# First token tile projected raw with its norm factor at the evacuation, and shuffled again later; masks loaded ahead of the shuffling

## The chip, the cores and the metric

The kernel runs on one core of one Trainium2 chip. The metric is the device time of one execution in microseconds; the time given for a kernel is the median of its runs. The profile is one execution, recorded by the hardware profiler, and its times count from the start of its span.

## What is computed

One layer of a hybrid encoder block over two batches, 512 prompt tokens and 1024 sample tokens, with D = 1024 channels. What matters here is its beginning:

```
h = rmsnorm(x) * norm_g                 # h = x * rsqrt(mean(x*x) + eps) * norm_g
proj = h @ w_in                         # 1024 -> 9216 columns
a_val, a_glu, z_a, q, k, v, z_b, g_logits = split(proj)
```

Behind it come a gated convolution branch (GLU, 31 taps, LayerNorm), neighbourhood attention over a grid of 64 columns with 16 heads, two output projections, sigmoid gates that merge them, a last projection, a residual add and a final RMSNorm. All is float32; a product is made of three TensorE passes over operands that are split in a high part and a low part (hi x hi, hi x lo, lo x hi).

## The kernel before

**Tokens.** The 1536 tokens are NT = 12 tiles of 128. Tile t is loaded into slot t % 8 of `xt`. `h` is wanted with channels on the partitions, as `xs[:, k, part, tokens]` for k = 0..7 and part = hi, lo. There are three ways to it:

- Tile 0: VectorE multiplies x by the token's norm factor `rstd` (`normalise(0)`, L1159), TensorE transposes it (`h_t(0)`), and ScalarE and VectorE write hi and lo, multiplying by the channel's gain `gcol` (L787, L1184).
- Tiles 1 to 4: `normalise(t)` multiplies by `rstd` and by the gain row `ngb` (L1164), `h_t(t)` transposes on TensorE (L1608), `h_hi` and `h_lo` split (L790, L1190). `ngb` is broadcast from HBM (L459); `normalise(1)` waits for it.
- Tiles 5 to 11 (`SHUFFLED` = 5), the shuffled path: `turn(t)` multiplies by `rstd` and `ngb` into `xn[t % 2]` in four pieces (L1175) and transposes blocks of 32 (L1178); SyncE (SP) writes `xn` to HBM scratch `x_d[t]` with four DMAs (L470), waits for these four to land, and reads the tile back into `xt` (L472). `h_hi(t)` on ScalarE waits for that read-back, `h_lo(t)` on VectorE for `h_hi(t)`.

**SP's queue.** `shuffle_x(t)` waits for `turn(t)`, issues four stores, waits for all of them and issues the read-back. Nothing behind it is issued meanwhile. The order before: x0, two weight pieces, x1, two weight pieces, `ngb`, x2 to x7, the pieces S_A and S_GLU (each 512 KB, eight lines of 512 bytes for each partition), x8, x9, then x10, shuffle 5, x11, shuffle 6, shuffle 7, the 1.5 MB of `masks` (L480), shuffles 8 to 11, six short parameter rows (L485), more weight pieces. The masks go to a place that overlaps the landing place of weight pieces 2 and 3, and so wait for `w_lo` 4, the end of their splitting.

**TensorE's order.** Three `warm` matmuls, eight transposes of the gain (`gcol`, L1673) with a `warm` behind every second and one at the end, `h_t(0)`, then `first_groups()`: token groups 0 and 1 (V columns) interleaved as weight pieces become ready (L1623), with `h_t(1)` behind the passes of pieces 0 to 2; then token groups 2 to 11 (L1588, 24 matmuls of 128x512 each), then G_A (columns of S_A over all 1536 tokens, L1570) and everything else. A token group waits for `x_lo` of its own tile, by halves.

**ScalarE's order.** In turn t of its loop: squares of a later tile (L775), `h_hi(t + 1)`, `take_v(t)`, which empties the PSUM bank of group t with the factor 0.5 (L803) and issues its store (L806). Behind the loop: `split_s(S_GLU)` (L744), `take_v(11)`, then the splits of two further pieces.

**VectorE's order.** In turn t: mean square of a later tile (L1150), `h_lo(t)`, `normalise(t + 1)` up to tile 4, `turn(t + 3)` from t = 2 on. Behind the loop the masks are cast (L1226).

**GpSimd** makes `rstd` (L667) and, ahead of `rstd` of tile 1, the low part of weight piece 0 (L664), for which it waits for `xn_ok` 2, the end of `normalise(0)`.

Of the kernel before, what the change touches and what calls it, by code (L numbers as in the profile page):

```python
# [29 lines left out]
P = 128  # L30
# [39 lines left out]
G_A = NT  # L70
# [101 lines left out]
def build(nc, x_prompt, x_sample, norm_g, w_in, b_gate, dw_w, dw_b, ln_g, ln_b, w_pw_a, rpb,  # L172
          w_o_b, w_out, final_g, masks, y_prompt, y_sample):
    with ExitStack() as ctx:
# [101 lines left out]
        rinv = small[:, 32:36]  # L276
        half = small[:, 36:37]
        rsf = small[:, 24:24 + NT]
        tail_sq = par[:, 1, 0:1]
# [10 lines left out]
        p_d = scratch("p_d", [4, 2 * P * 384])  # L290
        x_d = scratch("x_d", [NT, P, 4, 2 * P])
        tb_d = scratch("tb_d", [PAIRS, P, TOK])
# [14 lines left out]
        xp_ok, xr_ok, x_out, x_back = sem("xp_ok"), sem("xr_ok"), sem("x_out"), [sem(f"x_back{i}") for i in range(2)]  # L307
        x_hi, x_lo, x0_hi, x0_lo = sem("x_hi"), sem("x_lo"), sem("x0_hi"), sem("x0_lo")
        w_ld = [sem(f"w_ld{i}") for i in range(2)]
        w_ld2 = [sem(f"w_ld2{i}") for i in range(2)]  # L310
# [126 lines left out]
        def _(sp):  # L437
# [10 lines left out]
            def load_x(t):  # L448
                if t >= 8:
                    sp.wait_ge(ht_ps, 2 * (t - 8) + 2)  # L450
                sp.dma_start(xt[:, t % 8, :], tok_rows(x_prompt, x_sample, t)).then_inc(x_in[t % 8], 16)

# [6 lines left out]
            sp.dma_start(ngb, norm_g[0:1, :].to_broadcast([P, D])).then_inc(ng_in, 16)  # L459
            for t in range(2, 8):  # L460
                load_x(t)
            for s, c in ((S_A, C_A), (S_GLU, C_GLU)):
                piece_s(s, w_tile(w0, c * P))
            def shuffle_x(t):
# [8 lines left out]

            for t in range(8, NT):
                load_x(t)
                if t >= 10:
                    shuffle_x(t - 5)
            shuffle_x(7)
            sp.wait_ge(w_lo, 4)
            sp.dma_start(msk32, masks).then_inc(mask_in, 16)  # L480
            for t in range(8, NT):
                shuffle_x(t)
            for r, n, src in ((0, TAPS, dw_w[0]), (I_DWB, 1, dw_b[0:1, :]), (I_LNG, 1, ln_g[0:1, :]),
                              (I_LNB, 1, ln_b[0:1, :]), (I_BGA, 1, b_gate[0:1, 0:D]), (I_BGB, 1, b_gate[0:1, D:2 * D])):
                sp.dma_start(prow[r:r + n, :], src).then_inc(par_in, 16)  # L485
# [167 lines left out]
        def _(pool):  # L653
# [5 lines left out]
            for t in range(NT):  # L659
                if t == 1:  # L660

                    pool.wait_ge(w_hi, 1)
                    pool.wait_ge(xn_ok, 2)
                    nc.gpsimd.tensor_tensor(wt(0, 1), raw_of(0), wt(0, 0).bitcast(F32), ALU.subtract).then_inc(w_lo, 1)  # L664

                pool.wait_ge(ms_ok, t + 1)
                nc.gpsimd.tensor_tensor(rstd[:, t:t + 1], ssq[:, t:t + 1], half, ALU.pow).then_inc(rstd_ok, 1)  # L667
# [70 lines left out]
        def _(act):  # L738
# [39 lines left out]
            def h_hi(t, hf):  # L778
                if t >= SHUFFLED:
                    act.wait_ge(x_back[t % 2], 16 * ((t - SHUFFLED) // 2 + 1))  # L780
                else:
                    act.wait_ge(ht_ps, 2 * t + hf + 1)
                if t == 0:

                    act.wait_ge(gc_ok, 1)
                    for k in range(4 * hf, 4 * hf + 4):
                        nc.scalar.activation(xs[:, k, 0, 0:P], pH[k // 2][:, k % 2 * P:(k % 2 + 1) * P], ACT.Copy,  # L787
                                             scale=gcol[:, k:k + 1]).then_inc(x_hi if k % 4 == 3 else x0_hi, 1)
                    return
                nc.scalar.activation(split_of(xs[:, 4 * hf:4 * hf + 4, 0, t * P:(t + 1) * P]), h_of(t, hf),  # L790
                                     ACT.Copy).then_inc(x_hi, 1)

            def take_v(g):
# [6 lines left out]
                if NT <= g < NT + NCH:  # L800

                    act.wait_ge(u_ok, g - NT + 1)
                nc.scalar.activation(stage[:, g % 3, :], pg[b][:], ACT.Copy, scale=0.5).then_inc(g_out[b], 1)  # L803
                act.wait_ge(g_out[b], out)
# [51 lines left out]
            split_s(S_GLU)  # L856
            take_v(NT - 1)
            for s in range(S_V2, S_V2 + 2):
                split_s(s)
# [271 lines left out]
        def _(dve):  # L1131
# [21 lines left out]
            def normalise(t):  # L1153

                dve.wait_ge(rstd_ok, t + 1)
                if t == 0:
                    for hf in range(2):
                        x = xt[:, 0, chunk(hf)]
                        nc.vector.tensor_scalar(x, x, rstd[:, 0:1], None, ALU.mult).then_inc(xn_ok, 1)  # L1159
                    return  # L1160
                if t == 1:
# [4 lines left out]
            def turn(t):  # L1166

                dve.wait_ge(rstd_ok, t + 1)
                n = t - SHUFFLED
                after(dve, x_out, 64 * (n - 1))  # L1170
# [3 lines left out]
                for q in range(4):  # L1174
                    nc.vector.scalar_tensor_tensor(dst[:, :, q, :], src[:, :, q, :], rstd[:, t:t + 1], g[:, :, q, :], ALU.mult,  # L1175
                                                   ALU.mult).then_inc(xp_ok, 1)
# [3 lines left out]
            def h_lo(t, hf):  # L1180
                if t == 0:
                    for k in range(4 * hf, 4 * hf + 4):
# [4 lines left out]
                    return  # L1187
                dve.wait_ge(x_hi, 2 * t + hf + 1)
                rows = slice(4 * hf, 4 * hf + 4)
                nc.vector.tensor_tensor(split_of(xs[:, rows, 1, t * P:(t + 1) * P]), h_of(t, hf),  # L1190
                                        split_of(xs[:, rows, 0, t * P:(t + 1) * P].bitcast(F32)),
                                        ALU.subtract).then_inc(x_lo, 1)

            mean_square_x(0)
            normalise(0)
            dve.wait_ge(gc_ps, 1)
            nc.vector.tensor_copy(gcol, pS[0][:, 0:KT]).then_inc(gc_ok, 1)
            dve.wait_ge(gc_ok, 1)
            h_lo(0, 0)
            dve.wait_ge(w_lo, 1)  # L1200
            split_s(1)
            h_lo(0, 1)
            mean_square_x(1)
            normalise(1)
            split_s(2)
            split_s(3)
            for t in range(1, NT):
# [11 lines left out]
                if t == 2:  # L1219
                    mean_square_x(5)  # L1220
                if 2 <= t < NT - 3:
                    turn(t + 3)
                if t == 5:
                    split_s(4)
            dve.wait_ge(mask_in, 16)
            nc.vector.tensor_copy(mask, msk32).then_inc(mask_ok, 1)  # L1226

            dve.wait_ge(mask_ok, 1)
# [330 lines left out]
        def _(pe):  # L1559
# [36 lines left out]
            def h_t(t):  # L1596

                for hf in range(2):
                    pe.wait_ge(xn_ok, t + 2 if t else hf + 1)
                    if t == 1:  # L1600
# [71 lines left out]
            for k in range(KT):  # L1672
                mm = nc.tensor.transpose(pS[0][:, k:k + 1], grow[:, k * P:(k + 1) * P], ident[0:1, 0:1])  # L1673
                if k == KT - 1:
                    mm.then_inc(gc_ps, 1)
                if k % 2:
                    warm(1)
            warm(1)
            h_t(0)
            first_groups()  # L1680
            for t in range(2, NT):
# [168 lines left out]
```

## Time and profile before

| | us |
|---|---|
| median of 3 runs | 1742.33 |
| lowest, highest | 1741.95, 1744.92 |
| the profiled execution | 1742.66 |
| its span | 1740.8 |
| TensorE busy | 1727.8 (99%) |
| VectorE, ScalarE, GpSimd busy | 1159.6, 467.6, 203.8 |
| mean granted clock of TensorE | 0.997 |

The first 104 us are the stage that the diff touches: 87.0 us until G_A starts, and G_A behind it. A busy TensorE in this profile is not TensorE at its peak, since matmuls are pipelined and their ends are modelled. In a row of the timeline the brackets at the end tell how long the engine stood idle and what released it.

### The profile page before, as it was taken

The page shows a single profiled execution, that of the slowest core. Times are in us where ns is not written, and L with a number is a line of the kernel's source. Part 1 is how long each engine was busy: PE and PEld are TensorE (multiplying, and loading weights), DVE is VectorE, ACT ScalarE, POOL GpSimd, SP SyncE. Part 2 cuts the span into 40 slices and gives each one's busy share as a digit, 9 for nine tenths or more (in the row PEclk, how much of TensorE's full clock was granted, in tenths as well). Part 3 has the DMA queues.
Part 4 walks back from the last instruction along what each step waited for, and adds up shares of the span by engine and source line. Part 5 has one row for each costly group of instructions (what it writes and reads, how often), then busy time and mean ns, then how long its engine had stood idle before and what let it go on. Part 6 is the DMA issues. An engine that isn't in the chain of part 4 may idle for free.

```text
span 1740.8 us, 24644 instructions
## 1 busy us (share of the span) xinstructions
PE 1727.8 (99%) x8620; PEld 1409.8 (81%) x8620; DVE 1159.6 (67%) x1803; ACT 467.6 (27%) x931; POOL 203.8 (12%) x251
## 2 busy tenths in 40 slices
PE   9999999999999999999999999999999999999998
PEld 7788877888888888888888888888778888888886
DVE  6439354896689489669759948976985755335332
ACT  5321123222123222212222222221234344102222
POOL 1120011011011001101101110110110064000001
PEclk9999999999999999999999999999999999999999
DMA  8661335545435624634643453454458765643223
GB/s 304 215 107 49 100 92 132 165 139 158 127 84 153 167 65 135 170 93 114 176 131 81 148 150 103 114 163 120 110 166 291 258 202 171 199 133 109 73 91 127
DMA packets 299177, 247.56 MB, mean 142 GB/s; under 512 B 117815, under 2 KB 252999, under 8 KB 298988
## 3 DMA queue, kind: packets, MB, share of 16 engines
q1 hardware_dynamic: 246666, 153.04, 32.5%
q10 hardware_dynamic: 48578, 79.97, 13.3%
q0 software_dynamic: 3872, 13.75, 3.1%
q8 instruction: 37, 0.61, 0.1%
q14 instruction: 24, 0.20, 0.0%
HBM read 158.78 MB, written 87.90 MB: 142 GB/s over the span
## 4 chain that ended last, share of the span: by engine, by line
PE 95%; DMA 2%; DVE 1%; ACT 1%; issue 1%; SPq 0%; POOL 0%; ACTq 0%; POOLq 0%; DVEq 0%
PE pg L1570 75%; PE pg L1588 12%; PE pO L1743 4%; PE pS L1726 3%; DMA x_d<-work 1%; DVE xs L1143 1%; PE pS L1705 0%; PE pg L1615 0%; DMA m_d<-work 0%; PE pg L1623 0%; SPq L470 0%; DMA work<-x_d 0%; ACT work L775 0%; DVE work L1175 0%; DVE xs L1190 0%
## 5 line engine op out<-in xcount | busy, mean ns | idle before, releaser
L1570 PE MATMUL pg<-xs,ws 128*128 128x512 f32 x5688 | 1312.0, 391 | 0.3 <-DVE work L1470 0.3
L1570 PEld LDWEIGHTS pg<-xs,ws 128*128 128x128 f32 x5688 | 1062.7, 188 | 231.7 <-issue 11.1
L1257 DVE SCALAR_TENSOR_TENSOR work<-work 128x1551 f32<-128x1551 f32 x240 | 438.4, 1827 | 4.6
L1588 PE MATMUL pg<-ws,xs 128*128 128x512 f32 x960 | 225.9, 393 | 3.4 <-DVE xs L1190 3.4
L1588 PEld LDWEIGHTS pg<-ws,xs 128*128 128x128 f32 x960 | 182.1, 190 | 42.5 <-issue 3.8
L691 POOL TENSOR_TENSOR work<-work 128x384 f32<-128x384 bf16 (+1 forms) x72 | 62.2, 864 | 980.9 <-DVE small L1329 968.4
L1329 DVE CUSTOM_DVE_ANT_0 work<-pS,work 128x384 f32<-128x384 f32 (+1 forms) x192 | 88.6, 510 | 115.4 <-PE pS L1726 115.0
L982 ACT ACTIVATE work<-work,small 128x384 f32<-128x384 f32 (+1 forms) x192 | 109.2, 570 | 156.0 <-DVE small L1329 155.9
L1135 DVE TENSOR_TENSOR ws<-raw,ws 128x1024 fp32r<-128x1024 f32 x88 | 108.4, 1234 | 37.2 <-ACT ws L744 37.2
L744 ACT ACTIVATE ws<-raw 128x1024 fp32r<-128x1024 f32 x89 | 93.5, 1054 | 121.8 <-PE pg L1570 99.3
L1341 DVE STREAM_TRANSPOSE work<-work 128x384 f32<-128x384 f32 (+1 forms) x192 | 102.6, 534 | 6.6
L1339 DVE TENSOR_SCALAR work<-work,small 128x384 f32<-128x384 f32 (+1 forms) x192 | 88.7, 462 | 6.8
L957 ACT ACTIVATE work<-pg,work 128x512 f32<-128x512 f32 x48 | 33.0, 687 | 160.3 <-PE pg L1570 160.3
L691 POOL TENSOR_TENSOR work<-work,ws 128x384 f32<-128x384 bf16 (+1 forms) x72 | 64.4, 894 | 75.2 <-DMA ws<-rel_d 75.2
L1743 PE MATMUL pO<-work 128*64 128x128 f32 x1024 | 67.0, 278 | 0.0
L1743 PEld LDWEIGHTS pO<-work 128*64 128x64 f32 x1024 | 54.9, 137 | 13.8 <-issue 12.5
L1466 DVE SCALAR_TENSOR_TENSOR work<-qk,pg 128x512 f32<-128x512 f32 x24 | 16.5, 686 | 72.9 <-PE pg L1570 72.9
L1283 DVE SCALAR_TENSOR_TENSOR work<-work 128x512 f32<-128x512 f32 x24 | 16.3, 680 | 64.7 <-ACT work L946 51.6
L1538 DVE TENSOR_TENSOR work<-pg,work 128x512 f32<-128x512 f32 x23 | 15.9, 690 | 60.0 <-PE pg L1588 60.0
L1289 DVE TENSOR_TENSOR ws<-pg,qk 128x512 fp32r<-128x512 f32 x24 | 16.5, 689 | 46.6 <-ACT qk L846 46.6
L1143 DVE SCALAR_TENSOR_TENSOR xs<-work,xs 128x512 fp32r<-128x512 f32 x69 | 42.8, 684 | 5.9 <-ACT xs L897 5.9
L846 ACT ACTIVATE qk<-pg 128x512 fp32r<-128x512 f32 x24 | 14.3, 598 | 116.4 <-PE pg L1570 108.9
(118 smaller groups left out, 936.3 us busy)
## 6 DMA issues: line engine op xcount, KB each, us to landing
raw<-in_w_in SPq DMA_DIRECT2D x70, 512.0 KB, 4.4
p_d<-work SPq DMA_DIRECT2D x256, 96.0 KB, 2.1
work<-p_d ACTq DMA_DIRECT2D x64, 384.0 KB, 4.9
work<-v_d SPq DMA_DIRECT2D x128, 96.0 KB, 2.7
p_d<-work SPq DMA_DIRECT2D x128, 64.0 KB, 1.9
work<-p_d ACTq DMA_DIRECT2D x32, 256.0 KB, 4.4
v_d<-work ACTq DMA_DIRECT2D x24, 256.0 KB, 2.6
za_d<-work ACTq DMA_DIRECT2D x24, 256.0 KB, 2.0
```

What stands on the lines that cost most here:

```text
L691: nc.gpsimd.tensor_tensor(bt[:, 2 * (kd % 2) + h, 0:nk].rearrange("p (g c w) -> p g c w", g=4, w=BAND), mask[:, KIND_OFF[kd]:KIND_OFF[kd] ...
L744: nc.scalar.activation(wt(s, 0), raw_of(s), ACT.Copy).then_inc(w_hi, 1)
L982: nc.scalar.activation(t, t, ACT.Exp, scale=-1.0, bias=mn[:, x:x + 1], accum_out=rsum[:, x:x + 1]).then_inc(p_exp, 1)
L1135: nc.vector.tensor_tensor(wt(s, 1), raw_of(s), wt(s, 0).bitcast(F32), ALU.subtract).then_inc(w_lo, 1)
L1143: nc.vector.scalar_tensor_tensor(xs[:, k, 1, chunk(n)], src_of(k), scale, xs[:, k, 0, chunk(n)].bitcast(F32), ALU.mult, ALU.subtract).then ...
L1257: nc.vector.scalar_tensor_tensor(cv[:, 0:CLEN], u[:, k:k + CLEN], cur[:, k:k + 1], cv[:, 0:CLEN], ALU.mult, ALU.add).then_inc(tap_ok, 1)
L1329: nc.vector.tensor_tensor_reduce(out=head_of(tt, b, h), in0=pS[x][:, 0:nk], in1=bt[:, 2 * (kind_of(b) % 2) + h, 0:nk], scale=1.0, scalar=3 ...
L1339: nc.vector.tensor_scalar(t, t, rinv[:, x:x + 1], None, ALU.mult).then_inc(p_ok, 1)
L1341: nc.vector.transpose(t, t).then_inc(tr_done, 1)
L1570: last = nc.tensor.matmul(pg[b][:], wt(s, wpart)[:, k * P:(k + 1) * P], xs[:, k, xpart, chunk(n)], start=(j == 0 and wpart == 1), stop=(j ...
L1588: last = nc.tensor.matmul(pg[b][:], xs[:, k, xpart, t * P:(t + 1) * P], wt(s0 + k // 2, wpart)[:, chunk(k % 2)], start=(k == 0 and xpart = ...
L1743: mm = nc.tensor.matmul(pO[s % 2][rows, j * P:(j + 1) * P].rearrange("p (a q) -> p a q", a=4), vb[:, SEG_RG[s] + c, j, rows], p[:, c], sta ...
```

## The change

Tile 0 is no longer normalised before it is projected. `h_t(0)` transposes the raw x as soon as it has landed; its hi and lo parts still take the gain. The V columns of group 0 get the token's factor when the bank is emptied: `take_v(0)` scales by `hr` = 0.5 `rstd` (a new small VectorE instruction) in place of 0.5. Since `xs` then holds raw columns for tokens 0 to 127, tile 0 is loaded a second time as tile 12 (slot 4) and goes down the shuffled path: `turn(12)`, `shuffle_x(12)`, `h_hi(12)` and `h_lo(12)` write columns 0 to 127 again. G_A waits for that (`again_lo` 2). GpSimd no longer waits for `xn_ok`. The `warm` matmuls among the gain's transposes go; two stand behind `h_t(0)`.

In SP's queue x8 is issued right behind x7, the masks wait for `w_lo` 4 and stand ahead of all shuffles, then come x9, shuffle 5, S_A, x10, shuffle 6, S_GLU, x11, shuffle 7, x12 and shuffles 8 to 12.

```diff
@@ SyncE
             def load_x(t):
                 if t >= 8:
                     sp.wait_ge(ht_ps, 2 * (t - 8) + 2)
-                sp.dma_start(xt[:, t % 8, :], tok_rows(x_prompt, x_sample, t)).then_inc(x_in[t % 8], 16)
+                if t == 8:
+                    sp.wait_ge(sq_ok, 1)
+                sp.dma_start(xt[:, t % 8, :], tok_rows(x_prompt, x_sample, t % NT)).then_inc(x_in[t % 8], 16)
...
-            for t in range(2, 8):
+            for t in range(2, 9):
                 load_x(t)
-            for s, c in ((S_A, C_A), (S_GLU, C_GLU)):
-                piece_s(s, w_tile(w0, c * P))
+            sp.wait_ge(w_lo, 4)
+            sp.dma_start(msk32, masks).then_inc(mask_in, 16)
...
-            for t in range(8, NT):
-                load_x(t)
-                if t >= 10:
-                    shuffle_x(t - 5)
-            shuffle_x(7)
-            sp.wait_ge(w_lo, 4)
-            sp.dma_start(msk32, masks).then_inc(mask_in, 16)
-            for t in range(8, NT):
+            load_x(9)
+            for t in range(SHUFFLED, NT + 1):
                 shuffle_x(t)
+                if t == SHUFFLED:
+                    piece_s(S_A, w_tile(w0, C_A * P))
+                if t == SHUFFLED + 1:
+                    piece_s(S_GLU, w_tile(w0, C_GLU * P))
+                if t + 5 <= NT:
+                    load_x(t + 5)
...
             sp.wait_ge(x_lo, 3 * KT)
+            sp.wait_ge(again_lo, 2)
             sp.wait_ge(rel_out, 16 * QB)
@@ GpSimd
                     pool.wait_ge(w_hi, 1)
-                    pool.wait_ge(xn_ok, 2)
@@ ScalarE
-                nc.scalar.activation(split_of(xs[:, 4 * hf:4 * hf + 4, 0, t * P:(t + 1) * P]), h_of(t, hf),
-                                     ACT.Copy).then_inc(x_hi, 1)
+                c = t % NT * P
+                nc.scalar.activation(split_of(xs[:, 4 * hf:4 * hf + 4, 0, c:c + P]), h_of(t, hf),
+                                     ACT.Copy).then_inc(x_hi if t < NT else again_hi, 1)
...
-                nc.scalar.activation(stage[:, g % 3, :], pg[b][:], ACT.Copy, scale=0.5).then_inc(g_out[b], 1)
+                if g == 0:
+                    act.wait_ge(hr_ok, 1)
+                nc.scalar.activation(stage[:, g % 3, :], pg[b][:], ACT.Copy, scale=0.5 if g else hr).then_inc(g_out[b], 1)
...
             split_s(S_GLU)
             take_v(NT - 1)
+            for hf in range(2):
+                h_hi(NT, hf)
@@ VectorE
             def normalise(t):
                 dve.wait_ge(rstd_ok, t + 1)
-                if t == 0:
-                    for hf in range(2):
-                        x = xt[:, 0, chunk(hf)]
-                        nc.vector.tensor_scalar(x, x, rstd[:, 0:1], None, ALU.mult).then_inc(xn_ok, 1)
-                    return
...
-            mean_square_x(0)
-            normalise(0)
             dve.wait_ge(gc_ps, 1)
             nc.vector.tensor_copy(gcol, pS[0][:, 0:KT]).then_inc(gc_ok, 1)
+            mean_square_x(0)
...
             mean_square_x(1)
+            dve.wait_ge(rstd_ok, 1)
+            nc.vector.tensor_scalar(hr, rstd[:, 0:1], 0.5, None, ALU.mult).then_inc(hr_ok, 1)
             normalise(1)
...
-                if 2 <= t < NT - 3:
+                if 2 <= t < NT - 2:
                     turn(t + 3)
...
             nc.vector.tensor_copy(mask, msk32).then_inc(mask_ok, 1)
+            for hf in range(2):
+                h_lo(NT, hf)
@@ TensorE
-                    pe.wait_ge(xn_ok, t + 2 if t else hf + 1)
+                    pe.wait_ge(*(xn_ok, t) if t else (x_in[0], 16))
...
-                if k % 2:
-                    warm(1)
-            warm(1)
             h_t(0)
+            warm(2)
             first_groups()
...
+                if g0 == G_A:
+                    pe.wait_ge(again_lo, 2)
                 for n in range(NCH):
                     tile_group(g0 + n, s, n)
```

## Rows read from the trace of the kernel before

**Rows 1.** The page: busy time of the engines.

```profile
PE 1727.8 (99%) x8620; PEld 1409.8 (81%) x8620; DVE 1159.6 (67%) x1803; ACT 467.6 (27%) x931; POOL 203.8 (12%) x251
```

**Rows 2.** Waits of TensorE, whole span: us in total, times, longest.

```profile
PE pg L1588 <- DVE xs L1190: 3.4, 1, 3.4
```

**Rows 3.** Timeline: TensorE from group 8 on (start us, duration us).

```profile
62.38 24.76 PE L1588 MATMUL pg<-ws,xs 128*128 128x512 f32 x96 [3.40 <-DVE xs L1190]
...
86.97 16.96 PE L1570 MATMUL pg<-xs,qk 128*128 128x512 f32 x72
```

**Rows 4.** Stretches; PE, PEld, DVE, ACT, POOL busy, PEclk, DMA share, GB/s.

```profile
60.00:62.00 2.00, 0.00 (x0) 0.00 (x0) 0.49 (x2) 1.12 (x3) 0.55 (x1) 0.85 0.77 266
...
62.00:64.00 2.00, 1.62 (x4) 1.37 (x5) 2.00 (x6) 0.51 (x2) 0.00 (x0) 0.50 0.38 47
...
68.00:70.00 2.00, 2.00 (x10) 1.62 (x9) 0.40 (x1) 0.00 (x0) 0.00 (x0) 0.94 0.36 60
```

**Rows 5.** Timeline: SP's read-backs of shuffles, the load of x11, the masks.

```profile
33.20 0.34 SPq L472 DMA_DIRECT2D work<-x_d  x1
...
33.59 0.43 SPq L451 DMA_DIRECT2D work<-in_x_sample  x1
...
40.34 0.34 SPq L472 DMA_DIRECT2D work<-x_d  x1
...
45.76 0.34 SPq L472 DMA_DIRECT2D work<-x_d  x1
...
46.14 0.43 SPq L480 DMA_DIRECT2D work<-in_masks  x1
...
56.97 0.34 SPq L472 DMA_DIRECT2D work<-x_d  x1
...
74.04 0.34 SPq L472 DMA_DIRECT2D work<-x_d  x1
```

**Rows 6.** Line L459, load of the gain row: issue and landing.

```profile
L459 SPq DMA_DIRECT2D work<-in_norm_g x1: 496/496/496, 3.7 to 3.7; - x1
...
DMA to landing us min/median/max: 10.0/10.0/10.0
```

**Rows 7.** Line L443, pieces S_A and S_GLU: issues and landings.

```profile
L443 SPq DMA_DIRECT2D raw<-in_w_in x1: 379/379/379, 9.5 to 9.5; - x1
...
DMA to landing us min/median/max: 13.8/13.8/13.8
...
L443 SPq DMA_DIRECT2D raw<-in_w_in x1: 5411/5411/5411, 12.1 to 12.1; - x1
...
DMA to landing us min/median/max: 13.3/13.3/13.3
```

**Rows 8.** Stretches of the DMA engines: length, PEclk, DMA share, GB/s.

```profile
16.00:20.00 4.00, 1.00 1.02 406
...
50.00:51.00 1.00, 1.00 1.15 307
```

**Rows 9.** Timeline: normalising tile 0, TensorE's idle time, normalising tile 1.

```profile
6.12 0.88 DVE L1159 TENSOR_SCALAR work<-work,small 128x512 f32<-128x512 f32 x2 [0.68 <-POOL small L667]
...
13.79 1.67 PE L1623 MATMUL pg<-ws,xs 128*128 128x512 f32 x6 [1.35 <-ACT ws L744]
...
13.82 1.28 DVE L1164 SCALAR_TENSOR_TENSOR work<-work,small 128x1024 f32<-128x1024 f32 x1 [0.67 <-POOL small L667]
```

**Rows 10.** Timeline: emptying groups 10 and 11, and what ScalarE runs next.

```profile
81.72 0.60 ACT L803 ACTIVATE work<-pg 128x512 f32<-128x512 f32 x1 [3.27 <-PE pg L1588]
...
87.17 0.60 ACT L803 ACTIVATE work<-pg 128x512 f32<-128x512 f32 x1 [2.97 <-PE pg L1588]
...
88.24 2.05 ACT L744 ACTIVATE ws<-raw 128x1024 fp32r<-128x1024 f32 x2 [0.47 <-ACT work L803]
```

**Rows 11.** Timeline: a shuffled tile's split on ScalarE and VectorE.

```profile
60.88 1.15 ACT L790 ACTIVATE xs<-work 128x512 fp32r<-128x512 f32 x2 [5.08 <-DMA work<-x_d]
...
61.54 1.29 DVE L1190 TENSOR_TENSOR xs<-work,xs 128x512 fp32r<-128x512 f32 x2 [1.51 <-ACT xs L790]
```

More of the change, by code:

```diff
@@ L277, in build @@
         half = small[:, 36:37]
+        hr = small[:, 24:25]
         rsf = small[:, 24:24 + NT]
@@ L290, in build @@
         p_d = scratch("p_d", [4, 2 * P * 384])
-        x_d = scratch("x_d", [NT, P, 4, 2 * P])
+        x_d = scratch("x_d", [NT + 1, P, 4, 2 * P])
         tb_d = scratch("tb_d", [PAIRS, P, TOK])
@@ L308, in build @@
         x_hi, x_lo, x0_hi, x0_lo = sem("x_hi"), sem("x_lo"), sem("x0_hi"), sem("x0_lo")
+        again_hi, again_lo, hr_ok = sem("again_hi"), sem("again_lo"), sem("hr_ok")
         w_ld = [sem(f"w_ld{i}") for i in range(2)]
@@ L1166, in turn @@
             def turn(t):
-                dve.wait_ge(rstd_ok, t + 1)
-                n = t - SHUFFLED
+                if t < NT:
+                    dve.wait_ge(rstd_ok, t + 1)
+                else:
+                    dve.wait_ge(x_in[t % 8], 32)
+                n, r = t - SHUFFLED, rstd[:, t % NT:t % NT + 1]
                 after(dve, x_out, 64 * (n - 1))
@@ L1174, in turn @@
                 for q in range(4):
-                    nc.vector.scalar_tensor_tensor(dst[:, :, q, :], src[:, :, q, :], rstd[:, t:t + 1], g[:, :, q, :], ALU.mult,
+                    nc.vector.scalar_tensor_tensor(dst[:, :, q, :], src[:, :, q, :], r, g[:, :, q, :], ALU.mult,
                                                    ALU.mult).then_inc(xp_ok, 1)
@@ L1187, in h_lo @@
                     return
[L1188 to L1192, printed above, removed]
-            mean_square_x(0)
-            normalise(0)
+                dve.wait_ge(*(x_hi, 2 * t + hf + 1) if t < NT else (again_hi, hf + 1))
+                rows, c = slice(4 * hf, 4 * hf + 4), t % NT * P
+                nc.vector.tensor_tensor(split_of(xs[:, rows, 1, c:c + P]), h_of(t, hf),
+                                        split_of(xs[:, rows, 0, c:c + P].bitcast(F32)),
+                                        ALU.subtract).then_inc(x_lo if t < NT else again_lo, 1)
             dve.wait_ge(gc_ps, 1)
             nc.vector.tensor_copy(gcol, pS[0][:, 0:KT]).then_inc(gc_ok, 1)
+            mean_square_x(0)
             dve.wait_ge(gc_ok, 1)
```

## The prediction

> **What bounds the kernel now.** I read the page first: TensorE is busy for 1727.8 of 1740.8 us [rows 1], so a change of the first stage counts only by what it does to TensorE's idle time and clock there. The waits of TensorE come next. Over the whole span one wait stands out, 3.4 us ahead of a token group, released by the low part of a tile of x [rows 2]. The timeline places it: TensorE stood idle from 58.98 to 62.38 us, ahead of group 8 [rows 3]. The stretches around it show a second loss. The granted clock fell from 1.0 to 0.5 (2.4 to 1.2 GHz) inside that idle time and was back only shortly after 68 us [rows 4]. At the full clock a token group takes 5.44 us, the distance of two emptyings [rows 10], so groups 8 to 11 want 21.76 us; they took 86.97 - 62.38 = 24.59 [rows 3]. The clock cost 2.83 us, and the two losses are 6.23 us.
>
> Why tile 8 was late stands in SP's rows [rows 5]. From one read-back to the next SP needs: 5.42 us with nothing else in between (40.34 to 45.76), and 17.07 us for the last three (56.97 to 74.04, 5.69 each); over these four the mean is 5.62, already a little over TensorE's 5.44. With the load of x11 behind the read-back it was 7.14 (33.20 to 40.34), with the masks 11.21 (45.76 to 56.97). So one 512 KB load costs the queue 1.5 us, and 1.5 MB cost 5.6, or 1.9 for each 512 KB. The reason is that the DMA engines are full: at 50 us, with the masks on their way, their busy share is over 1 [rows 8]. A load ahead of the four stores delays their landing, and SP waits for it.
>
> **The head.** Tile 0 now reaches TensorE some 1.5 us earlier: `normalise(0)` (0.88 us, from 6.12) is gone, and with it GpSimd's wait for it [rows 9]. ScalarE's splits of pieces 1 to 3 move forward by about as much, and the idle time of 1.35 us that ended with one of them [rows 9] moves with them. But `h_t(1)` needs `normalise(1)`, and that needs the gain row. This row was issued at 3.7 us and landed 10.0 later, at 13.7 [rows 6]; nothing ahead of it in SP's queue changes. `normalise(1)` began at 13.82 before [rows 9], so it can gain 0.1 us and no more, and behind it on VectorE stand the splits of pieces 2 and 3, which groups 0 and 1 need. The front of the stage gains 0.1 us; TensorE waits ahead of `h_t(1)` instead. If the gain row did not hold it back, the gain would be some 1.3 us, the upper end. The small `hr` runs in VectorE's wait for the gain row, at nothing; were that cover gone it would cost its 0.15 or so. The removed `warm` matmuls leave TensorE with less to do before 15 us (a wait for piece 2 and one for `h_t(1)`, some 3 us together in two parts). After 1.35 us of idle time there the clock stayed; I take it that it stays, and keep a fall (2.8 us by the one seen) for the range.
>
> **The masks.** They are issued once piece 3 is split, behind x7 and x8. At 406 GB/s [rows 8] 512 KB take 1.3 us; ten tiles, four pieces, the gain row and the masks are 18 times that, 23 us from about 4 us on, so all is landed by 28 us. The stores of shuffle 5 are issued in the last 4 us ahead of its read-back, on which `turn(5)` decides, so that read-back stays at 33.2. This removes the 5.6 us from SP's cycle 8.
>
> **The loads among the shuffles.** What went ahead of the shuffles now stands between them: S_A and x10 behind shuffle 5, S_GLU and x11 behind shuffle 6, x12 behind shuffle 7. Before, only x11 and the masks did. For x rows I take 1.5 us each, the cycle with x11. For a piece in lines of 512 bytes I take 2.1: S_A landed at 9.5 + 13.8 = 23.3 and S_GLU at 12.1 + 13.3 = 25.4 [rows 7], so the piece held the full queue 2.1 us. Bounds: 1.3 for each load, with a good part of a microsecond per cycle filled in where the engines idle, and 1.9 and 2.9 if both suffer as the masks did.
>
> Read-backs then go out at 33.2; 42.4 (5.6 + 2.1 + 1.5); 51.6; 58.7 (5.6 + 1.5); 64.3; 69.9; 75.5; and 81.1 for tile 12. TensorE started group 8 at 5.41 us behind the issue of its read-back (56.97 to 62.38), which holds landing, half of a split on ScalarE and half of one on VectorE [rows 3, 5 and 11]. So tile 6 is ready at 47.8, just in time (group 6 starts near 48.1); tile 7 at 57.0, while TensorE wants it at 58.98 - 5.44 = 53.5. That is a stall of 3.5 us, like the one of before, and I let the clock fall as it did then: group 7 ends at 57.0 + 5.44 + 2.83 = 65.3. Tile 8 (64.1) and tiles 9 to 11 (69.7, 75.3, 80.9) are then ready in time, and group 11 ends at 65.3 + 4 x 5.44 = 87.1. Before it ended at 86.97. So the stall moves from group 8 to group 7, and the front of the stage comes out even: bounds 84.2 (next part) and 89.
>
> **The tail.** G_A now waits for `again_lo` 2. The read-back of tile 12 lands near 85 (3.9 us behind its issue, as from 56.97 to 60.88 [rows 5 and 11]), so it doesn't decide. What decides is ScalarE's order: `h_hi(12)` stands behind `take_v(11)`, which waits for group 11 itself. Before, G_A started at 86.97 and the emptying began at 87.17, the next ScalarE instruction, behind the store's issue, at 88.24 [rows 10]. In its place `h_hi(12)` would start, 1.27 us after the group's end. Its two halves start `h_lo` 0.66 later, which takes 1.29 [rows 11], and TensorE follows in about 0.14 (half of L1190's 1.29 behind 61.54 is near 62.2, group 8 began at 62.38). That is 1.27 + 0.66 + 1.29 + 0.14 = 3.36 us in which TensorE has nothing to do, where before G_A ran straight on. It is a wait of the length that brought the clock down before. With the same 2.83 us the tail costs 6.2. Queued behind `h_lo(12)` on VectorE are the pads of `u` and the splits of S_GLU and of the next pieces; they are wanted 17 us later (G_A runs from 86.97 for 16.96 us [rows 3]) and hide there. GpSimd's table work waits for tile 11 only. `turn(12)` finds its place on VectorE between two tiles that come 5.6 us apart, as the turns before it did: nothing. `hr` as scale of `take_v(0)` changes no duration that I can name.
>
> **The sum** against the profiled execution (1742.66 us, of which 1740.8 are span): front 87.1 - 86.97 = +0.1, tail +3.36 + 2.83 = +6.2, together +6.3. TensorE's other waits are none that could take this up [rows 2], so it reaches the end. The median of before is 0.3 us below the profiled execution: 1742.3 + 6.2 = 1748.5 us.
>
> **Rivals.** (a) *The tail without the clock.* Same stalls, but the clock holds through the wait ahead of G_A, since the fall before came some 2.4 us into the idle time and may come or not in 3.36: +3.5, 1745.8, on the bound of what counts as slower. Chance 0.19. (b) *The loads run at the full rate.* If the engines take each extra 512 KB in 1.3 us and part of it in the 1 us that they idle in a cycle, cycles 6 and 7 take 8.2 and cycle 8 6.9 us. Tile 7 is ready at 55.0, a stall of 1.5 that leaves the clock alone, tile 11 at 78.8, and group 11 ends at 84.2: front -2.8, tail +6.2 or, with the clock held, +3.4. That is 1742.9 to 1745.7, not slower by what counts. Full shares at 16 us speak for it, the masks' 11.21 us against it. Chance 0.18. The Trainium skill, "DMA: Bandwidth & Descriptors", section "Anatomy of one DMA", puts the variable part of a DMA at its bytes over 436 GB/s, on top of a fixed part near 2 us; as an estimate by it each extra load would cost 1.2 us, and the front would be at this rival's end. (c) *The shuffles keep pace.* If the stores don't queue behind the loads, no tile is late, the 6.23 us of before go, and the tail costs 3.36 with the clock held: -3.0, 1739.4. It decides if cycles 6 and 7 stay under 7.5 us. The 7.14 for one load speaks against it. Chance 0.06. (d) *More is lost.* The clock falls in the head too, or the loads cost as the masks did (tile 7 ready near 59): up to 3 us on top, 1751.5. Chance 0.12. The forecast has 0.45.
>
> **How the numbers follow.** A measurement of this kernel can tell some 0.2% (3.5 us) from no change. Slower than that: forecast 0.45, (d) 0.12, half of (a) 0.09: 0.66. Within: the other half of (a) 0.10, (b) 0.18, half of (c) 0.03: 0.31. Faster: 0.03. The range reaches from the low end of (b) to the end of (d): 1742.5 to 1751.5; (c) is left out.
>
> **What would show it.** `normalise(1)` starting at 13.7 to 13.8; read-backs of shuffles 6 and 7 at 42 and 51 to 52, or at 41 and 49 for (b); an idle time of TensorE of 1.5 to 3.5 us ahead of group 7 and none ahead of group 8; one of 3.2 to 3.5 us ahead of G_A released by VectorE's split; the granted clock at 0.5 behind each. The forecast is wrong if group 11 ends before 84 us, if ScalarE or VectorE reach tile 12 before group 11 is emptied, or if TensorE's later waits grow or shrink.

## The result and the profile after

The changed kernel takes 1748.79 us in the median of 8 runs (1746.51 to 1749.6), the kernel before 1742.57 us (8 runs beside them, 1740.91 to 1744.92). The ratio is 1.0031, with a 95% interval of 1.0023 to 1.0040: slower by 0.3%, or 6.2 us. The forecast was 1748.5. The profiled execution took 1749.6 us, with a span of 1747.8, which is 7.0 more than before.

The page of the changed kernel, busy time (as [rows 1]), and its waits of TensorE (as [rows 2]; us in total, times, longest):

```profile
PE 1728.4 (99%) x8614; PEld 1407.6 (81%) x8614; DVE 1170.7 (67%) x1809; ACT 469.1 (27%) x933; POOL 203.1 (12%) x251
```

```profile
PE pg L1598 <- DVE xs L1197: 4.6, 3, 2.4
PE pg L1580 <- DVE xs L1197: 3.1, 1, 3.1
...
PE pg L1633 <- ACT ws L748: 1.0, 1, 1.0
PE pS L1618 <- DVE work L1168: 0.9, 1, 0.9
```

TensorE's busy time is 0.6 us more than it was; the waits have changed. One wait of 3.4 us has become three ahead of token groups, 4.6 together, and a new one of 3.1 ahead of G_A (L1580). The timeline of TensorE tells where (as [rows 3]):

```profile
14.46 1.09 PE L1618 MATMUL pS<-ident,work 128*128 128x128 f32 x8 [0.89 <-DVE work L1168]
...
48.90 5.70 PE L1598 MATMUL pg<-ws,xs 128*128 128x512 f32 x24 [1.58 <-DVE xs L1197]
57.03 24.31 PE L1598 MATMUL pg<-ws,xs 128*128 128x512 f32 x96 [2.43 <-DVE xs L1197]
81.96 5.72 PE L1598 MATMUL pg<-ws,xs 128*128 128x512 f32 x24 [0.61 <-DVE xs L1197]
90.74 18.60 PE L1580 MATMUL pg<-xs,qk 128*128 128x512 f32 x72 [3.06 <-DVE xs L1197]
109.27 0.69 PE L1675 MATMUL pS<-ident,work 36*128 36x36 f32 x8
109.88 16.61 PE L1580 MATMUL pg<-xs,ws 128*128 128x512 f32 x72
```

These are `h_t(1)`; the groups 6, 7 to 10 and 11 with the waits ahead of them; G_A; the parameter transposes; and the GLU groups. G_A starts at 90.74 where it started at 86.97 [rows 3]: 3.8 us late. It runs until 109.27, 18.5 us where it ran 16.9. The GLU groups start at 109.88 and before at 104.47: 5.4 us late. The stretches show why G_A is longer (PE, PEld, DVE, ACT and POOL busy, PEclk, DMA share, GB/s; as [rows 4]):

```profile
56.00:58.00 2.00, 0.96 (x3) 0.86 (x4) 1.29 (x2) 1.53 (x4) 0.00 (x0) 0.83 0.94 333
58.00:60.00 2.00, 2.00 (x6) 1.52 (x6) 1.10 (x3) 0.79 (x2) 0.00 (x0) 0.50 0.66 181
...
90.00:92.00 2.00, 1.26 (x4) 1.00 (x5) 1.87 (x6) 0.00 (x0) 0.78 (x2) 0.87 0.07 26
92.00:94.00 2.00, 2.00 (x6) 1.60 (x5) 0.00 (x0) 0.00 (x0) 2.00 (x4) 0.50 0.78 97
94.00:96.00 2.00, 2.00 (x8) 1.59 (x8) 0.28 (x1) 1.06 (x1) 2.00 (x5) 0.78 1.07 294
```

The granted clock fell to 0.5 (1.2 GHz) right behind the wait ahead of group 7, and again right behind the one ahead of G_A. SP's read-backs (as [rows 5]):

```profile
33.68 0.34 SPq L476 DMA_DIRECT2D work<-x_d  x1
...
43.30 0.34 SPq L476 DMA_DIRECT2D work<-x_d  x1
...
51.93 0.34 SPq L476 DMA_DIRECT2D work<-x_d  x1
...
58.83 0.34 SPq L476 DMA_DIRECT2D work<-x_d  x1
...
82.05 0.34 SPq L476 DMA_DIRECT2D work<-x_d  x1
```

From one to the next SP needs 9.62 us with S_A and x10 in between, 8.63 with S_GLU and x11, 6.90 with x12, and 5.81 on average over the last four, which carry nothing. The tail, on ScalarE and VectorE (as [rows 10 and 11]):

```profile
87.72 0.60 ACT L810 ACTIVATE work<-pg 128x512 f32<-128x512 f32 x1 [2.98 <-PE pg L1598]
88.34 0.34 ACTq L813 DMA_DIRECT2D v_d<-work  x1
88.73 1.15 ACT L795 ACTIVATE xs<-work 128x512 fp32r<-128x512 f32 x2 [0.41 <-ACT work L810]
89.39 1.29 DVE L1197 TENSOR_TENSOR xs<-work,xs 128x512 fp32r<-128x512 f32 x2 [5.31 <-ACT xs L795]
```

`h_hi(12)` starts as soon as ScalarE is free of group 11, at 88.73. Tile 12 itself does not hold it up, though by a small margin: its read-back landed 5.7 us behind the issue at 82.05, so at 87.7, only 1 us ahead of that. VectorE had stood idle for 5.3 us.

### The profile page after: what moved, and what is told of

It is laid out like the page before. It is cut to its first block, busy times and chain, and to the rows that moved or that the text cites. A ratio compares the mean times of both kernels' runs of the same rounds, so it can differ in the third digit from the quotient of the medians.

```text
span 1747.8 us, 24648 instructions
## 1 busy us (share of the span) xinstructions
PE 1728.4 (99%) x8614; PEld 1407.6 (81%) x8614; DVE 1170.7 (67%) x1809; ACT 469.1 (27%) x933; POOL 203.1 (12%) x251
## 4 chain that ended last, share of the span: by engine, by line
PE 93%; DMA 3%; SPq 1%; DVE 1%; ACT 1%; issue 1%; ACTq 0%; POOL 0%; POOLq 0%; DVEq 0%
PE pg L1580 74%; PE pg L1598 11%; PE pO L1753 3%; PE pS L1736 3%; DMA x_d<-work 2%; SPq L474 1%; DMA work<-in_norm_g 1%; DMA work<-p_d 0%; PE pS L1715 0%; DMA c_d<-work 0%; DMA work<-x_d 0%; DMA p_d<-work 0%; SPq L540 0%; ACT work L991 0%; DVE xs L1197 0%
## 5 line engine op out<-in xcount | busy, mean ns | idle before, releaser
L1580 PE MATMUL pg<-xs,ws 128*128 128x512 f32 x5688 | 1312.4, 391 | 0.6 <-issue 0.4
L1580 PEld LDWEIGHTS pg<-xs,ws 128*128 128x128 f32 x5688 | 1062.2, 188 | 233.1 <-issue 12.8
L748 ACT ACTIVATE ws<-raw 128x1024 fp32r<-128x1024 f32 x89 | 93.5, 1053 | 127.8 <-PE pg L1580 91.8
L1349 DVE TENSOR_SCALAR work<-work,small 128x384 f32<-128x384 f32 (+1 forms) x192 | 95.1, 495 | 6.8
L1753 PEld LDWEIGHTS pO<-work 128*64 128x64 f32 x1024 | 54.8, 136 | 14.5 <-issue 12.5
```

The lines of the kernel that those rows point to most:

```text
L748: nc.scalar.activation(wt(s, 0), raw_of(s), ACT.Copy).then_inc(w_hi, 1)
L1349: nc.vector.tensor_scalar(t, t, rinv[:, x:x + 1], None, ALU.mult).then_inc(p_ok, 1)
L1580: last = nc.tensor.matmul(pg[b][:], wt(s, wpart)[:, k * P:(k + 1) * P], xs[:, k, xpart, chunk(n)], start=(j == 0 and wpart == 1), stop=(j ...
L1753: mm = nc.tensor.matmul(pO[s % 2][rows, j * P:(j + 1) * P].rearrange("p (a q) -> p a q", a=4), vb[:, SEG_RG[s] + c, j, rows], p[:, c], sta ...
```

## The experiments

Names with a_ are made from the changed kernel, those with b_ from the one before. Times are medians, and each ratio is to runs of the kernel before on the same chip: 1742.45 us beside the first four kernels, 1742.64 beside the four with the table stores held back, 1742.75 beside the last three.

**The new order of SP's queue alone (b_order).** The kernel before, with the masks ahead of the shuffles and S_A, x10, S_GLU and x11 among them, and nothing else of the change:

```diff
-            for t in range(2, 8):
+            for t in range(2, 9):
                 load_x(t)
-            for s, c in ((S_A, C_A), (S_GLU, C_GLU)):
-                piece_s(s, w_tile(w0, c * P))
+            sp.wait_ge(w_lo, 4)
+            sp.dma_start(msk32, masks).then_inc(mask_in, 16)
...
-            for t in range(8, NT):
-                load_x(t)
-                if t >= 10:
-                    shuffle_x(t - 5)
-            shuffle_x(7)
-            sp.wait_ge(w_lo, 4)
-            sp.dma_start(msk32, masks).then_inc(mask_in, 16)
-            for t in range(8, NT):
+            load_x(9)
+            for t in range(SHUFFLED, NT):
                 shuffle_x(t)
+                if t == SHUFFLED:
+                    piece_s(S_A, w_tile(w0, C_A * P))
+                if t == SHUFFLED + 1:
+                    piece_s(S_GLU, w_tile(w0, C_GLU * P))
+                if t + 5 < NT:
+                    load_x(t + 5)
```

> The kernel before with SP's order of the changed kernel (masks ahead of all shuffles, S_A and x10, S_GLU and x11 among them), but no tile 12 and tile 0 as before. Theory (the front comes out even: what the masks gave back, the loads among the shuffles take): read-backs 6 and 7 near 43.5 and 52.5, a stall ahead of group 7 of some 3 us in place of the one ahead of group 8, group 11 done within 1.5 us of 87.0; time 1742.5 to 1744, say 1743.3. Rival (the new order is what costs the 6 us): 1747 to 1749. Rival (the loads are free and the masks alone mattered): 1738 to 1740.

Measured: 1742.45 us, ratio 1.0000 (0.9991 to 1.0009). Its timeline, SP and TensorE:

```profile
42.41 0.34 SPq L472 DMA_DIRECT2D work<-x_d  x1
...
51.65 0.34 SPq L472 DMA_DIRECT2D work<-x_d  x1
```

```profile
57.11 29.93 PE L1588 MATMUL pg<-ws,xs 128*128 128x512 f32 x120 [3.58 <-DVE xs L1190]
86.88 16.96 PE L1570 MATMUL pg<-xs,qk 128*128 128x512 f32 x72
```

The read-backs are at 42.4 and 51.7, the wait stands ahead of group 7 and not of group 8, it is 3.58 us and not 3.40, and G_A starts at 86.88 and not at 86.97. The reordering pays what it gets, within the 0.09% of the interval. The 6 us of the change are not in it. What this order costs together with an eighth shuffle, it does not show.

**The tail: ScalarE's order (a_hi_first).**

```diff
+            for hf in range(2):
+                h_hi(NT, hf)
             split_s(S_GLU)
             take_v(NT - 1)
-            for hf in range(2):
-                h_hi(NT, hf)
```

> The changed kernel with one move in ScalarE's queue: h_hi(12) stands ahead of the split of S_GLU and of the emptying of group 11 instead of behind it. Theory (the tail is lost to this order): the read-back of tile 12 is issued near 82.1 us and lands near 86, so both halves are split by 88, TensorE's wait ahead of G_A shrinks from 3.1 us to under 0.6, and the clock holds there. 1748.8 - 2.8 - 1.6 = 1744.4 us, with G_A starting near 88. Rival (tile 12 itself comes too late through SP's queue, whatever ScalarE's order): the wait stays above 2 us and the time near 1748.

Measured: 1747.53 us (1744.8 to 1750.36), ratio 1.0028 (1.0016 to 1.0040). That is 1.3 us under the changed kernel where 4.4 were expected, and the intervals of the two overlap. Its timeline, TensorE at G_A and at GLU, ScalarE ahead of GLU:

```profile
89.53 17.07 PE L1580 MATMUL pg<-xs,qk 128*128 128x512 f32 x72 [1.67 <-DVE xs L1197]
...
109.66 15.70 PE L1580 MATMUL pg<-xs,ws 128*128 128x512 f32 x61 [2.44 <-ACT work L845]
```

```profile
107.97 1.06 ACT L748 ACTIVATE ws<-raw 128x1024 fp32r<-128x1024 f32 x1 [9.59 <-DMA raw<-in_w_in]
108.94 1.07 ACT L845 ACTIVATE work<-pg 128x512 f32<-128x512 f32 x2
```

The wait ahead of G_A shrank from 3.06 to 1.67 us in this execution (more than expected was left, since the read-back of tile 12 landed only at 87.5, 5.4 us behind its issue and not 3.9; now it is the tile that ScalarE waits for), and G_A took its 17 us. But GLU started at 109.66, where it started at 109.88 in the changed kernel. A new wait of 2.44 us stands ahead of it, released by ScalarE's emptying of a bank of G_A (L845). That emptying is queued behind the split of weight piece 8 (L748), for whose load ScalarE stood idle for 9.59 us. So the tail's 4.7 us (3.06 and 1.6 of clock) overlap with a floor that lies right below. Here GLU started 1.7 us behind the landing of piece 8 (107.97 to 109.66). In the changed kernel that piece landed at 106.66, so by the same 1.7 us (an estimate) GLU could have started at 108.35 at the earliest, 1.5 us ahead of 109.88. No more than that was to be had from the tail alone, and the median gave 1.3. Why the load is late is the subject of the next runs.

**The tail's clock (a_fill).** Seven 128x128 matmuls into an unused bank ahead of the wait:

```diff
                 if g0 == G_A:
+                    for _ in range(7):
+                        nc.tensor.matmul(pS[1][:, 0:P], ident[:], ident[:], start=True, stop=True)
                     pe.wait_ge(again_lo, 2)
```

> The changed kernel with seven 128x128 matmuls (0.4 us each, into an unused PSUM bank) on TensorE ahead of its wait for again_lo 2. Nothing reads them. Theory (the tail costs twice, by its wait and by the clock that falls in it): G_A starts no earlier, at 90.7, but the granted clock stays at 1.0 behind it, and G_A takes 16.9 us instead of 18.5: 1748.8 - 1.6 to 2.8 = 1746 to 1747.2. Rival (G_A is long behind the wait for another reason, loads of tile 12's columns or a bank): G_A keeps its 18.5 us and the time stays at 1748.8.

Measured: 1747.20 us (1745.59 to 1752.08), ratio 1.0031 (1.0021 to 1.0040). Its timeline and a stretch behind the wait:

```profile
91.34 17.06 PE L1580 MATMUL pg<-xs,qk 128*128 128x512 f32 x72 [1.50 <-DVE xs L1197]
```

```profile
92.00:94.00 2.00, 2.00 (x10) 1.61 (x9) 0.48 (x1) 0.00 (x0) 2.00 (x4) 1.00 0.56 64
```

The seven took 1.7 us together (from 88.12), not 0.4 us each, so a wait of 1.50 us was left. The clock stayed at 1.0 and G_A took 17.1 us instead of 18.6: the mechanism is as expected. The median is 1.6 us lower, which is also as expected, but the ratio's interval is that of the changed kernel, so the time doesn't prove it.

**The front's stall of before (b_masks_last).** The kernel before, with the masks behind shuffle 11:

```diff
-            shuffle_x(7)
+            for t in range(7, NT):
+                shuffle_x(t)
             sp.wait_ge(w_lo, 4)
             sp.dma_start(msk32, masks).then_inc(mask_in, 16)
-            for t in range(8, NT):
-                shuffle_x(t)
```

> The kernel before with one move: the masks are loaded behind shuffle 11 instead of ahead of shuffle 8. Theory (one wait of 3.4 us and the clock that it takes down, both due to the masks in SP's cycle 8, cost 6.2 us): no wait of TensorE over 1 us ahead of groups 5 to 11, the clock at 1.0 throughout, 1742.6 - 6.2 = 1736.4 us, less if SP's 5.6 us cycles fall behind TensorE's 5.44. Rival (the masks are then late for VectorE's cast, and with it the splits behind it, so the wait turns up at G_A or in the next groups): 1740 to 1743.

Measured: 1741.10 us (1738.88 to 1744.35), ratio 0.9995 (0.9986 to 1.0004). TensorE's timeline, ScalarE ahead of GLU, and the DMA engines meanwhile:

```profile
80.63 16.96 PE L1569 MATMUL pg<-xs,qk 128*128 128x512 f32 x72
...
100.32 16.58 PE L1569 MATMUL pg<-xs,ws 128*128 128x512 f32 x72 [2.13 <-ACT work L837]
```

```profile
98.64 1.06 ACT L743 ACTIVATE ws<-raw 128x1024 fp32r<-128x1024 f32 x1 [9.26 <-DMA raw<-in_w_in]
```

```profile
88.00:92.00 4.00, 1.00 0.95 60
```

G_A starts at 80.63, 6.34 us ahead of before: the two losses of 6.23 us that the prediction read from the trace are real and go together. Ahead of GLU 2.13 us come back, by the same wait as in a_hi_first. The load of piece 8 took 11 us, at a time at which the DMA engines are 95% busy and move 60 GB/s. What fills them, as the next runs show, are GpSimd's sixteen table stores (`rel_d`), made of runs of 192 bytes. With long lines the engines moved 406 GB/s at a share of 1.02 [rows 8]. The Trainium skill, "DMA: Bandwidth & Descriptors", section "Specifications", asks for at least 512 bytes for the full rate; the row agrees. The profiled execution, the fastest of the kernel's 11 runs, is 3.8 us below before; the median is only 1.35 below, which by its interval is no change.

**The table stores held back (four kernels).** One line on GpSimd, `pool.wait_ge(w_lo, 9)` ahead of the table stores, so that they are issued once piece 8 is split. The first scores, which use what they write, start at 222.5 us before.

```diff
             pool.wait_ge(tab_in, 16)
+            pool.wait_ge(w_lo, 9)
             for c in range(QB):
```

With the masks last:

> The kernel before with the masks behind shuffle 11, and GpSimd's sixteen table stores (rel_d) held back until weight piece 8 is split (w_lo 9). Theory (what the front gave in the run with the masks last was taken back by one wait ahead of the GLU groups: piece 8 lands 11 us behind its issue because the table stores fill the DMA engines, ScalarE waits for it with the emptying of G_A's second bank queued behind): no wait ahead of GLU, which starts near 98.2 instead of 100.3; 1736 to 1737 us in the median, 0.35% under before. Rival (the rest is lost elsewhere, later than 110 us, or by run to run spread): the GLU wait goes but the median stays near 1741.

Measured: 1737.94 us (1736.12 to 1740.38), ratio 0.9974 (0.9964 to 0.9984).

```profile
82.97 16.96 PE L1570 MATMUL pg<-xs,qk 128*128 128x512 f32 x72
...
100.47 16.61 PE L1570 MATMUL pg<-xs,ws 128*128 128x512 f32 x72
```

No wait ahead of GLU is left. The load of piece 8 shows why (its issue, and the time to its landing), in b_masks_last and here:

```profile
L443 SPq DMA_DIRECT2D raw<-in_w_in x1: 368/368/368, 87.5 to 87.5; - x1
...
DMA to landing us min/median/max: 11.1/11.1/11.1
```

```profile
L443 SPq DMA_DIRECT2D raw<-in_w_in x1: 368/368/368, 91.0 to 91.0; - x1
...
DMA to landing us min/median/max: 3.6/3.6/3.6
```

In this execution G_A started 2.3 us later than in b_masks_last (`normalise(1)` started 0.6 us later, and tiles 9 and 10 came 0.4 and 0.6 us late), so GLU starts no earlier than there, at 100.47 and not at 100.32. That the held stores are worth something rests on the wait that is gone and on the two ratios, whose intervals lie apart; the median is 1 to 2 us above what was expected. This kernel beats both kernels, by 4.7 us and 10.9 us.

Alone:

> The kernel before with GpSimd's table stores held back until w_lo 9 and nothing else. Theory (in the kernel before piece 8 landed 2 to 3 us ahead of being needed, so the table stores cost nothing): 1742.5 us, same; G_A and GLU start where they did (87.0 and 104.5). Rival (the table stores slow more than that one load, or their delay makes the bias of the first unit late): away from 1742.5 by over 2 us.

Measured: 1741.97 us, ratio 1.0000 (0.9990 to 1.0009). As expected: nothing to gain as long as TensorE comes late.

On the changed kernel with the tail cut:

> The changed kernel with h_hi(12) ahead of the emptying of group 11, and the table stores held back until w_lo 9. Theory (cutting the tail alone gave nothing since the wait for piece 8 took its place): the 2.4 us ahead of GLU go, GLU starts at 106.5 to 107.5 instead of 109.7, 1744.5 to 1745.5 us. Rival (the 6 us of the change lie elsewhere): 1747 or more.

Measured: 1745.35 us (1743.04 to 1746.34), ratio 1.0014 (1.0005 to 1.0023).

```profile
87.19 17.07 PE L1581 MATMUL pg<-xs,qk 128*128 128x512 f32 x72 [0.22 <-DVE xs L1198]
...
104.81 16.61 PE L1581 MATMUL pg<-xs,ws 128*128 128x512 f32 x72
```

The wait ahead of G_A is 0.2 us and none stands ahead of GLU. The median is 3.4 us below the changed kernel's: this much of the 6.2 the tail costs, once the floor below it is gone. GLU starts at 104.81, 0.3 us behind before.

On the changed kernel alone:

> The changed kernel with the table stores held back until w_lo 9 and nothing else. Theory (here the wait ahead of G_A delays TensorE past the point at which piece 8 matters): no change, 1748 to 1749 us, wait of 3.1 us ahead of G_A as before. Rival (the table stores are a cost of the changed kernel by themselves): 1746 or less.

Measured: 1748.25 us (1746.71 to 1751.53), ratio 1.0036 (1.0022 to 1.0050), with a wait of 3.1 us ahead of G_A:

```profile
91.06 19.67 PE L1581 MATMUL pg<-xs,qk 128*128 128x512 f32 x72 [3.06 <-DVE xs L1198]
```

As expected. Behind the same wait G_A took 19.7 us here and 18.6 in the changed kernel. So tail and table stores are each worth little alone and 3.4 us together.

**The gain row (a_gain_early).** Its load stands ahead of pieces 2 and 3.

> The changed kernel with the load of the gain row moved two places forward in SP's queue, ahead of weight pieces 2 and 3. Theory (the head's gain is held back by the landing of the gain row, not by GpSimd's factor or ScalarE): normalise(1) starts at 11.9 to 12.4 us instead of 13.1, released by the factor and no longer by the row; pieces 2 and 3 land 1.3 us later, so that of TensorE's waits the one for piece 2 grows and the one for h_t(1) goes. The time stays within 1 us of 1748.8, since SP's queue of shuffles decides at group 7. Rival (the row's landing doesn't matter): normalise(1) stays at 13.1.

Measured: 1750.35 us, a single execution, so that the expected "within 1 us of 1748.8" is neither met nor refuted. Its timeline on VectorE and TensorE, and a stretch:

```profile
12.82 1.28 DVE L1168 SCALAR_TENSOR_TENSOR work<-work,small 128x1024 f32<-128x1024 f32 x1 [0.61 <-POOL small L671]
```

```profile
13.19 2.13 PE L1633 MATMUL pg<-ws,xs 128*128 128x512 f32 x6 [2.16 <-ACT ws L748]
```

```profile
14.00:16.00 2.00, 2.00 (x9) 1.61 (x8) 2.00 (x3) 0.50 (x1) 0.00 (x0) 0.54 1.02 412
```

`normalise(1)` is now released by the token factor, at 12.82 where 11.9 to 12.4 was expected, and TensorE waits 2.16 us for piece 2 instead. Here the clock fell in the head too, the case that the prediction kept for its range. In this queue the row that comes forward pushes pieces 2 and 3 back.

**All of it together (a_best, a_best_gain).** S_A, S_GLU and x10 ahead of the shuffles, x11 and x12 among them, masks last, `h_hi(12)` and `h_lo(12)` early, the split of S_GLU ahead of the cast of the masks, table stores late; the second one with the gain row early as well.

```diff
...
-            sp.wait_ge(w_lo, 4)
-            sp.dma_start(msk32, masks).then_inc(mask_in, 16)
+            for s, c in ((S_A, C_A), (S_GLU, C_GLU)):
+                piece_s(s, w_tile(w0, c * P))
...
             load_x(9)
+            load_x(10)
             for t in range(SHUFFLED, NT + 1):
                 shuffle_x(t)
-                if t == SHUFFLED:
-                    piece_s(S_A, w_tile(w0, C_A * P))
-                if t == SHUFFLED + 1:
-                    piece_s(S_GLU, w_tile(w0, C_GLU * P))
-                if t + 5 <= NT:
-                    load_x(t + 5)
+                if t + 6 <= NT:
+                    load_x(t + 6)
+            sp.wait_ge(w_lo, 4)
+            sp.dma_start(msk32, masks).then_inc(mask_in, 16)
...
```

> The changed kernel with all that the runs showed taken out: S_A, S_GLU and x10 loaded ahead of the shuffles, only x11 and x12 among them, the masks behind shuffle 12; h_hi(12) ahead of the emptying of group 11, h_lo(12) and the split of S_GLU ahead of the cast of the masks; table stores held back until w_lo 9. Theory: no wait above 1 us ahead of groups 5 to 11, G_A near 81 us, 1737.5 us, level with the kernel before with the masks last and the table stores late (1737.9), since the 0.7 us of the head go into the eighth shuffle. Rival (projecting tile 0 raw costs some us by itself, whatever the order): 1741 or more. Rival (it gains once it is freed): 1736 or less.

> The run before with the gain row loaded ahead of pieces 2 and 3 too. Theory (the head gains up to 1 us if the row no longer holds it, but pieces 2 and 3 are late by 1.3 us in its place): G_A within 1 us of the run before, 1737 to 1738 us. Rival (the row alone held the head): 1 us or more less than the run before.

Measured: 1743.95 us, ratio 1.0007 (0.9998 to 1.0016), and 1745.12 us, ratio 1.0013 (1.0004 to 1.0022). Timeline of a_best, TensorE from G_A on, and ScalarE:

```profile
85.34 11.47 PE L1581 MATMUL pg<-xs,qk 128*128 128x512 f32 x48 [0.64 <-DVE xs L1197]
98.89 5.86 PE L1581 MATMUL pg<-xs,qk 128*128 128x512 f32 x24 [2.08 <-ACT work L845]
```

```profile
96.02 1.06 ACT L748 ACTIVATE ws<-raw 128x1024 fp32r<-128x1024 f32 x1 [10.10 <-DMA raw<-in_w_in]
```

Missed by 6 and 7 us: what came in is the number of the rival, that projecting tile 0 raw costs some us by itself. G_A starts at 85.3, not at 81: tiles 7, 9 and 10 still come late (3.0 us of waits in all, 2.1 of them ahead of group 7, with x12 in the cycle). And a wait of 2.08 us stands inside G_A: SP issued the load of the next weight piece (the first of the two behind S_GLU) only at 83.5 and it landed 12.5 us later, behind the masks, and ScalarE waits for it with the emptying of G_A's first bank queued behind. In b_masks_last_rel, with seven shuffles ahead of the masks, the same load went out at 75.0 and took 13.6 us, and nothing waited for it on TensorE. So the wait is a cost of the eighth shuffle in this order, which moves all that follows in SP's queue back. Whether another order would hide it too was not tried, so that the raw tile costs time in any order is not shown. With the gain row early as well G_A starts at the same 85.3, as expected, and the median is not lower.

## Why the prediction was right

**The bound.** Right, and shown: b_masks_last gave G_A 6.34 us back where 6.23 were read.

**The head.** The step that the gain row holds `normalise(1)` was right; the sizes were off. Tile 0 reached TensorE 3.1 us earlier (4.44 for 7.54) and the first group started 1.9 us earlier (7.26 for 9.15), where 1.5 was forecast; it changed little, since the wait moved to piece 2 and `h_t(1)` as said (1.0 and 0.9 us). `normalise(1)` gained 0.7 us in the profiled execution, not "0.1 us and no more":

```profile
13.12 1.28 DVE L1168 SCALAR_TENSOR_TENSOR work<-work,small 128x1024 f32<-128x1024 f32 x1 [1.39 <-DMA work<-in_norm_g]
```

The row landed at 13.0 us, 0.7 earlier than before. That is outside the 13.7 to 13.8 that the prediction gave as a sign. The term "10.0 us to landing" was one sample of a quantity that varies: in the changed kernel and the five others made from it that load the row in the same place, `normalise(1)` started between 12.54 and 14.23 us, at 13.5 on average, 0.3 ahead of before.

**Masks and loads.** Right. The sum had cycles of 9.2, 9.2 and 7.1 us; b_order showed 9.33 and 9.24, the changed kernel 9.62, 8.63 and 6.90. Over its clean cycles of 5.81 that is 7.7 us for five loads, 1.5 each, where rival (b) had 1.3. The Trainium skill, "DMA: Bandwidth & Descriptors", section "Anatomy of one DMA", gives bytes over 436 GB/s for the moving part of one DMA, and that for the path from GpSimd; the estimate of 1.2 us each by it is below what these cycles show for loads of SP.

**The stall and its place.** One of 3.5 us ahead of group 7 was forecast. It came in two parts, 1.58 ahead of group 6 and 2.43 ahead of group 7, and 0.61 more ahead of group 11. The clock fell at group 7, as taken, but was at 0.5 for 3.4 us there and not for the 6.8 of before. Missed was that read-back 5 went out at 33.68 and not at 33.2, and that the clean cycles of 5.81 fall behind TensorE's 5.44. Group 11 ended at 87.7, forecast 87.1: the head's gain was spent there too. That the front comes out even was right within 0.6 us, and b_order shows it in the time as well.

**The tail.** The mechanism was right, and the length of the wait nearly (3.36 forecast, 3.06 measured, just under the 3.2 to 3.5 that the prediction gave as a sign). That the read-back of tile 12 "doesn't decide" held by 1 us only: it landed at 87.7 and not near 85. The clock fell, but it cost 1.6 us in G_A (18.5 less 16.9), not 2.83. By the stretches above it was at 0.5 for 0.5, 2.0 and 0.9 us, 3.4 together, where before it was for 6.8. The term of 2.83 was one sample of a quantity that varies: behind the same wait of 3.06 us the fall cost 2.7 us in a_late_rel (19.6 from the start of G_A to the next group, less 16.9) and 1.4 in a_gain_early. So TensorE is 5.4 us late at GLU, where 6.3 were forecast.

In the profiled execution another 1.6 us came later than 228 us. Of the 13 profiled executions of all kernels the stretch from the first scores to the end took 1518 to 1520.4 us, with no order by kernel that these single executions could show, so I count that as spread and not as the change. That median and forecast agree within 0.3 us is then partly luck: the forecast is right by its steps within about 1 us.

**What the prediction didn't see.** It said that TensorE's other waits could not take a loss up. True, and the loss reached the end. But the 6.2 us that it put on the tail are not what comes back without the tail. a_hi_first was expected to give 4.4 and gave 1.3 us, since GLU then waited for piece 8, which landed no earlier; with the table stores out of the way, 3.4. In the same way the 6.23 us of before, removed alone, gave 1.4 us in the median, and 4.7 with the table stores held back. The rest that remains in a_hi_first_rel, 2.7 us over before in the median, was not split up further and its cause stays open: its front still has waits of 4.6 us ahead of token groups, but in its profiled execution, the fastest of its 11 runs, GLU was only 0.3 us late.

**The rivals.** (a), the clock holding through the tail, was the case in none of the three profiles with a wait of 3 us ahead of G_A (the changed kernel, a_late_rel, a_gain_early), only where it was filled with matmuls down to 1.5. (b) and (c) fell by SP's rows. (d), the clock falling in the head, was seen once, in a_gain_early.

## What to carry to other kernels

A load that is moved out of one gap of a serial queue can be paid for in the next, as it was here: add up the queue cycle by cycle, with what lies between store and wait, before expecting anything of a new order. Work that feeds the next stage should not stand behind the evacuation of the last group of the stage before, since TensorE then stalls even if the data has arrived. And before pricing a stall at what its removal brings, look for the wait that would be last next; here it was a weight load of 11 us that took 3.6 once table stores were held back, stores whose result TensorE's scores need only some 100 us later.

## What was not expected of the hardware

- A fall of the granted clock didn't follow the length of the idle time. In the changed kernel it fell around an idle time of 2.43 us ahead of group 7 (and 1.58 us one group earlier); in a_hi_first it stayed at 1.0 through 3.26 us ahead of the same group, and then fell around 2.44 us ahead of GLU. In rows:

```profile
54.00:56.00 2.00, 0.00 (x0) 0.00 (x0) 1.08 (x2) 0.51 (x1) 0.55 (x1) 1.00 0.82 268
56.00:58.00 2.00, 1.01 (x5) 0.87 (x6) 1.29 (x2) 1.53 (x4) 0.00 (x0) 1.00 0.98 345
...
110.00:112.00 2.00, 2.00 (x7) 1.55 (x6) 1.39 (x3) 0.95 (x2) 0.75 (x2) 0.54 0.88 60
```

- What a fall costs varies as much: 2.83 us before, and behind one and the same wait of 3.06 us ahead of G_A 1.6 in the changed kernel, 2.7 in a_late_rel and 1.4 in a_gain_early.
- The gain row, the same load in the same place of the queue, landed over a range of 1.7 us from one kernel's execution to another's (12.5 to 14.2); it was issued between 3.7 and 4.7 and took 8.8 to 9.8. A term taken from one landing in a full queue needs a range of that size.
